# RWKV output made separately for prompt and samples, fillers redistributed, and first output-projection products issued earlier

## The diff under test

- `rw_out` is split: part 0 (prompt columns) runs right after the scan and before tile 2, part 1 (sample columns) after the sample states. Its last VectorE steps become a stage `rw_last`, for the prompt after tile 2. Tile 2's first score products now wait for part 0's square root.
- The sample masks XB, XV, XU get a second buffer, so that GpSimd makes those of the second pair of heads without waiting for the products of the first.
- Fillers: 4 more after each of tiles 0 and 1, several of 1 to 3 inside the sample states and both output parts; 5 instead of 11 before the second pair of heads, 8 and 3 instead of 16 after the variances. In all 60 instead of 42 before attention, and the same total.
- `ahead` issues the first 4, then 6 of the 8 products of the first unit of `w_out` before the last group sums are scaled, in the chunk order of `CHUNKS`; group 1 is scaled before `sgu` 1. It also issues all 8 products of the first unit of `ca_wo` ahead of the sample rows' transposes, and 3 products of block O_B+1 ahead of a norm, whose tiles 1 and 2 are taken apart.
- On the DMA queue the loads of blocks 15 and 16 go ahead of the store of the sample states, and two sample key blocks earlier between weight blocks.

```diff
 UNITS, LAST = linear_units()
+CHUNKS = {LAST[OUT_A - 1]: (0, 1, 2, 3, 6, 7, 4, 5)}
+GROUPS_OF = {4: (0, 1), 6: (3,), 8: (2,)}
 ADDS = ("w_out", "ca_wo")
 EVAC = []
 for _u in UNITS:
...
         [("lin", 0), ("mem_stat", None), ("lin", 1), ("lin", 2), ("mem_turn", None), ("lin", 3), ("rw_pre", None), ("rw_kk", None), ("rw_vec", None), ("rw_tile", 0), ("rw_tile", 1),
-         ("lf_input", None), ("rw_scan", None), ("lf", None), ("decays", None), ("rw_tile", 2), ("rw_sample", None),
-         ("rw_out", None), ("fill", 11), ("gsum", 0), ("attn", None), ("sgu_gate", None), ("gscale", (0, GA)),
+         ("lf_input", None), ("rw_scan", None), ("rw_out", 0), ("lf", None), ("decays", None), ("rw_tile", 2),
+         ("rw_last", 0), ("rw_sample", None), ("rw_out", 1), ("rw_last", 1), ("fill", 11), ("gsum", 0), ("attn", None),
+         ("sgu_gate", None), ("gscale", (0, GA)),
          ("gscale", (0, GB)), ("sattn_soft", None), ("sgu_norm", None), ("sattn", None), ("sgu", 0), ("gsum", 1),
-         ("sgu", 1), ("gsum", 3), ("sgu", 2), ("fill", 19), ("gsum", 2), ("gscale", (1, GA)), ("gscale", (3, GA)),
-         ("gscale", (2, GA))]
+         ("gscale", (1, GA)), ("sgu", 1), ("gsum", 3), ("sgu", 2), ("fill", 19), ("ahead", (OUT_A, 4)), ("gsum", 2),
+         ("gscale", (3, GA)), ("ahead", (OUT_A, 6)), ("gscale", (2, GA))]
         + [("lin", OUT_A), ("gscale", (1, GB)), ("lin", OUT_A + 1), ("gscale", (3, GB)), ("lin", OUT_A + 2), ("gscale", (2, GB))]
         + [("lin", OUT_A + 3), ("stat", (0, 1)), ("lin", OUT_B), ("part", 0), ("lin", OUT_B + 1)]
         + [("stat", (0, 2)), ("lin", OUT_B + 2), ("lin", OUT_B + 3), ("norm", (0, (1, 2))), ("stat", (0, 0))]
         + [("lin", Q_A + i) for i in range(4)] + [("norm", (0, (0,)))] + [("lin", Q_B + i) for i in range(4)]
         + [("scross_k", None), ("cross", None), ("scross_v", None)] + [("lin", O_A + i) for i in range(4)]
-        + [("stat", (1, 1)), ("lin", O_B), ("part", 1), ("lin", O_B + 1), ("stat", (1, 2)), ("norm", (1, (1, 2)))]
+        + [("stat", (1, 1)), ("lin", O_B), ("part", 1), ("ahead", (O_B + 1, 3)), ("stat", (1, 2)), ("norm", (1, (1,))),
+           ("lin", O_B + 1), ("norm", (1, (2,)))]
         + [("lin", HEAD_A[0]), ("score", (0, "A")), ("lin", O_C), ("lin", O_C + 1), ("first", 0), ("stat", (1, 0))]
         + [("lin", HEAD_A[1]), ("score", (1, "A")), ("lin", HEAD_A[2]), ("score", (2, "A"))]
         + [("residual", 1), ("norm", (1, (0,))), ("first", 1)]
...
         sp.dma_start(io["o_pwkv"], ST[:, 8, :, :]).then_inc(S.sem("out_sp"), 16)
+        for b in range(15, 17):
+            load_block(b)
         sp.wait_ge(*at("dve_rw", "swkv"))
         sp.dma_start(io["o_swkv"], NPr[:]).then_inc(S.sem("out_sp"), 16)
-        for b in range(15, 17):
-            load_block(b)
...
             load_block(b)
-        for i, b in enumerate((0, 2, 4, 6, 1, 3, 5, 7)):
+            if b > 25:
+                k = 2 * (b - 26)
+                sp.dma_start(MR[:, k, :], io["mk_s"][k]).then_inc(S.sem(f"mr{k}_in"), 16)
+        for i, b in enumerate((None, 4, 6, 1, 3, 5, 7, None)):
             load_block(Q_A + i)
-            sp.dma_start(MR[:, b, :], io["mk_s"][b]).then_inc(S.sem(f"mr{b}_in"), 16)
+            if b is not None:
+                sp.dma_start(MR[:, b, :], io["mk_s"][b]).then_inc(S.sem(f"mr{b}_in"), 16)
         for b in (0, 2, 1, 3, 4, 6, 5, 7):
             sp.wait_ge(*at("pe_mr", ("k", b % 2)))
             sp.dma_start(MR[:, b, :], io["mv_s"][b]).then_inc(S.sem(f"mr{b}_in"), 16)
...
-        def product(u, k):
+        def product(u, step):
...
             src = x_of_block(b)
-            if k == 0:
+            k = CHUNKS.get(u, range(KC))[step]
+            first, last = step == 0, step == KC - 1
+            if first:
                 if u == LAST[b - 1] or u == 0:
                     pe.wait_ge(S.sem(f"w{b % RING}_in"), 16 * (b // RING + 1))
                 if u == LAST[11]:
...
                 t0, m = TILES[t]
-                ins = mm(PS[0:m, u % 2, 0:nn], a[:, k, t0:t0 + m], w[:, 0:nn], start=k == 0, stop=k == KC - 1)
-            if k == KC - 1:
+                ins = mm(PS[0:m, u % 2, 0:nn], a[:, k, t0:t0 + m], w[:, 0:nn], start=first, stop=last)
+            if last:
                 ins.then_inc(*inc("pe_lin", ("unit", u + 1)))
+
+        begun = {}
+
+        def ahead(argument):
+
+            b, end = argument
+            if b == OUT_A:
+                for g in GROUPS_OF[end]:
+                    pe.wait_ge(*at("dve_gn", (g, GA)))
+            elif b == O_A:
+                pe.wait_ge(*at("dve_cx", ("o", len(CUNITS) - 1)))
+            for step in range(begun.get(b, 0), end):
+                product(LAST[b - 1], step)
+            begun[b] = end
...
                 pe.wait_ge(*at("dve_cx", "ys"))
-                pe.wait_ge(*at("dve_cx", ("o", len(CUNITS) - 1)))
             for u in range(LAST[b - 1] if b else 0, LAST[b]):
-                for k in range(KC):
+                for k in range(begun.pop(b, 0), KC):
                     product(u, k)
...
-        def headsum(src, bank, step):
+        def headsum(src, bank, step, span=(0, N)):
+            lo, hi = span
             for c in range(2):
-                ins = mm(PS[:, bank + c, 0:N], cst("headsum"), src[:, c, :], start=True, stop=True)
+                ins = mm(PS[:, bank + c, 0:hi - lo], cst("headsum"), src[:, c, lo:hi], start=True, stop=True)
             ins.then_inc(*inc("pe_rw", step))
...
             if t == 2:
-                pe.wait_ge(*at("dve_st", 7))
+                pe.wait_ge(*at("act_rw", ("yrs", 0)))
             for i, par, c, h, ph in heads():
                 ins = mm(PS[0:m, 2 + par, c * 2 * m:(c + 1) * 2 * m], bh[ph, c, t0:t0 + m],
                          KR[ph, c, 0:2, t0:t0 + m], start=True, stop=True)
...
                 ins.then_inc(*inc("pe_rw", ("mn", t, cc)))
+            gap(("mn", t), 4)
...
             for c in range(2):
-                gap(("x", c), 11)
+                gap(("x", c), (11, 5)[c])
                 pe.wait_ge(*at("pool_rw", ("x", c)))
                 pair = [(2 * c + par, slice(HD * par, HD * par + HD)) for par in range(2)]
                 for h, ph in pair:
-                    mm(PS[ph, 2 + c, :], WA[0:TS, 0, hs(h)], XB[:, :, ph], start=True, stop=True,
+                    mm(PS[ph, 2 + c, :], WA[0:TS, 0, hs(h)], XB[c][:, :, ph], start=True, stop=True,
                        skip_group_check=True)
                 for h, ph in pair:
-                    mm(PS[ph, 6 + c, :], TOK[0:TS, 2, hs(h)], XV[:, :, ph], start=True, stop=False,
+                    mm(PS[ph, 6 + c, :], TOK[0:TS, 2, hs(h)], XV[c][:, :, ph], start=True, stop=False,
                        skip_group_check=True)
+                gap(("xv", c), 2)
                 for h, ph in pair:
-                    ins = mm(PS[ph, 6 + c, :], TOK[0:TS, 1, hs(h)], XU[:, :, ph], start=False, stop=True,
+                    ins = mm(PS[ph, 6 + c, :], TOK[0:TS, 1, hs(h)], XU[c][:, :, ph], start=False, stop=True,
                              skip_group_check=True)
                 ins.then_inc(*inc("pe_rw", ("smn", c)))
             for c in range(2):
+                gap(("ss", c), 3)
                 pe.wait_ge(*at("dve_rw", ("smn", c)))
                 if c == 0:
                     pe.wait_ge(*at("act_rw", ("y0", 2)))
...
-        def rw_out():
-
-            pe.wait_ge(*at("dve_rw", ("smn", 1)))
-            for n in range(8):
-                for i, par, c, h, ph in heads():
-                    ins = mm(PS[ph, 2 + par, c * T + n * CH:c * T + (n + 1) * CH], ST[ph, n, c, :],
-                             YLT[ph, c, n * CH:(n + 1) * CH], start=True, stop=True, skip_group_check=True)
-            ins.then_inc(*inc("pe_rw", "yst"))
-            for b in range(B):
-                for i, par, c, h, ph in heads():
-                    ins = mm(PS[ph, 6 + par, c * TS + b * Q:c * TS + (b + 1) * Q], S0T[ph, b, c, :],
-                             YLT[ph, c, T + b * Q:T + (b + 1) * Q], start=True, stop=True, skip_group_check=True)
-            ins.then_inc(*inc("pe_rw", "yss"))
-            pe.wait_ge(*at("dve_rw", "swkv"))
-            pe.wait_ge(*at("dve_rw", "y"))
-            headsum(Y0, 4, "mean")
-            gap("ysq", 4)
-            pe.wait_ge(*at("act_rw", "ysq"))
-            headsum(t1, 2, "var")
-            gap("var", 16)
+        def rw_out(part):
+
+            if part == 0:
+                pe.wait_ge(*at("dve_st", 7))
+                for n in range(8):
+                    for i, par, c, h, ph in heads():
+                        ins = mm(PS[ph, 2 + par, c * T + n * CH:c * T + (n + 1) * CH], ST[ph, n, c, :],
+                                 YLT[ph, c, n * CH:(n + 1) * CH], start=True, stop=True, skip_group_check=True)
+                    if n % 4 == 3:
+                        gap(("yst", n), 1)
+            else:
+                pe.wait_ge(*at("dve_rw", ("smn", 1)))
+                for b in range(B):
```

(119 more changed lines are left out.)

## The computation

```python
pa, pb, pc, pd = jnp.split(rmsnorm(xp, norm_g[l, 0]) @ w_in[l], IN_SPLITS, axis=-1)
ya, s_fin, sh = rwkv7_mixer(pa, ...)          # the samples go the same way, from stored states
yb, kb, vb, lfb = fox_prompt(pb, b_f[l])
yc, _ = sgu(pc, *cp)
yd, kd, vd = dilated_prompt(pd, slopes)
xp = xp + merge_groups(ya, yb, yc, yd, out_g[l], w_out[l])
mk, mv = memory_kv(mem_prompt, ca_mem_g[l], ca_wk[l], ca_wv[l])
xp = xp + cross_attend(rmsnorm(xp, norm_g[l, 1]), ca_wq[l], ca_wo[l], mk, mv)
xp = xp + peer_ffn(rmsnorm(xp, norm_g[l, 2]), peer_wq[l], peer_keys[l], peer_u[l], peer_v[l])

def merge_groups(ya, yb, yc, yd, out_g, w_out):
    y = jnp.stack([ya, yb, yc, yd], axis=-2).astype(jnp.float32)
    y = y * lax.rsqrt(jnp.mean(y * y, axis=-1, keepdims=True) + NORM_EPS)
    return (y.reshape(y.shape[:-2] + (MIX_W,)) * out_g) @ w_out
```

## Where the time went without the edit

| | |
|---|---|
| median of 3 runs | 1236.27 us (1234.36 to 1239.31) |
| the profiled execution's own time | 1233.2 us |
| its span | 1231.4 us |
| TensorE matmuls busy | 1076.4 us (87%) |
| VectorE, ScalarE, GpSimd busy | 658.7, 445.9, 381.1 us |
| mean granted TensorE clock | 0.967 |
| HBM read, written | 396.92 MB, 5.42 MB |

### One profiled run, no edit

One profiled execution on the slowest core, in us unless ns is written; L12 is line 12 of the kernel. 1 busy time (PEld: TensorE's weight loads), 2 busy tenths in 40 slices (PEclk: granted clock), 3 DMA queues, 4 the chain that ended last, 5 costly groups with the idle time before them and its releaser, 6 DMA issues.

```text
span 1231.4 us, 13365 instructions
## 1 busy us (share of the span) xinstructions
PE 1076.4 (87%) x4630; PEld 612.7 (50%) x4630; DVE 658.7 (53%) x1697; ACT 445.9 (36%) x1264; POOL 381.1 (31%) x382
## 2 busy tenths in 40 slices
PE   7999999899899999899999999886877878887776
PEld 5777877676588668444544454332322322232111
DVE  2362232555420325765766576667666666667454
ACT  3232220333021311444534453445344443444343
POOL 0510003460000002344544445453543434344330
PEclk9999997899899999899999999999999999999989
DMA  8421032652687957999999999999999999999994
GB/s 323 138 103 35 35 108 77 259 199 87 271 326 317 376 207 259 427 426 428 426 426 428 426 426 427 427 426 427 427 426 428 427 425 428 426 427 427 426 427 179
DMA packets 62067, 403.74 MB, mean 328 GB/s; under 512 B 8560, under 2 KB 11568, under 8 KB 15408
## 3 DMA queue, kind: packets, MB, share of 16 engines
q0 software_dynamic: 43520, 306.24, 59.2%
q1 hardware_dynamic: 16176, 94.56, 19.9%
q10 hardware_dynamic: 2304, 2.10, 0.5%
HBM read 396.92 MB, written 5.42 MB: 327 GB/s over the span
## 4 chain that ended last, share of the span: by engine, by line
PE 54%; DMA 29%; ACT 8%; DVE 5%; issue 2%; POOL 1%; ACTq 0%; SPq 0%; POOLq 0%; DVEq 0%
PE ps L1166 18%; DMA near<-peer_uv,idx 16%; PE ps L654 13%; DMA far<-peer_uv,idx 11%; PE ps L662 9%; PE ps L762 2%; ACT dg L1491 1%; PE ps L1149 1%; ACT L1471 1%; ACT L1482 1%; DVE near L2068 1%; ACT wv L1486 1%; DMA W<-w_out 1%; DMA W<-ca_wq 1%; PE ps L1079 1%
## 5 line engine op out<-in xcount | busy, mean ns | idle before, releaser
L1166 PE MATMUL ps<-near,dg 128*128 128x512 f32 (+1 forms) x896 | 442.4, 622 | 76.8 <-ACT dg L1491 76.6
L2159 POOL DMA_INDIRECT near<-peer_uv,idx x224 | 246.9, 1102 | 418.5 <-PE ps L1166 305.6
L2068 DVE CUSTOM_DVE_ANT_0 near<-near,XN 128x1024 f32<-128x1024 f32 x206 | 252.2, 1224 | 136.1 <-DMA near<-peer_uv,idx 135.4
L1166 PEld LDWEIGHTS ps<-near,dg 128*128 128x128 f32 (+1 forms) x896 | 159.3, 189 | 291.4 <-ACT dg L1491 150.1
L654 PE MATMUL ps<-xT,W 128*128 128x288 f32 (+2 forms) x896 | 192.1, 355 | 3.8 <-DMA W<-ca_wq 1.8
L654 PEld LDWEIGHTS ps<-xT,W 128*128 128x128 f32 x896 | 149.2, 195 | 76.0 <-issue 56.7
L1482 ACT ACTIVATE gl<-act 128x1 f32<-128x1 f32 x288 | 58.1, 202 | 324.6 <-DVE act L2068 324.3
L1166 PE MATMUL ps<-far,dg 128*128 128x512 f32 (+1 forms) x256 | 125.3, 623 | 32.0 <-ACT dg L1491 32.0
L1491 ACT ACTIVATE dg<-const,wv 128x128 f32<-128x128 f32 (+1 forms) x288 | 113.0, 393 | 9.5
L1166 PEld LDWEIGHTS ps<-far,dg 128*128 128x128 f32 (+1 forms) x256 | 41.4, 176 | 115.9 <-ACT dg L1491 73.6
L2159 POOL DMA_INDIRECT far<-peer_uv,idx x64 | 64.9, 1015 | 85.6 <-PE ps L1166 79.6
(11 more groups left out here) (391 smaller groups left out, 1097.7 us busy)
## 6 DMA issues: line engine op xcount, KB each, us to landing
W<-w_in SPq DMA_DIRECT2D x11, 1024.0 KB, 4.9
W<-peer_wq SPq DMA_DIRECT2D x11, 1024.0 KB, 8.7
W<-w_out SPq DMA_DIRECT2D x8, 1024.0 KB, 5.8
W<-ca_wq SPq DMA_DIRECT2D x8, 1024.0 KB, 8.0
MR<-mk_s SPq DMA_DIRECT2D x8, 1024.0 KB, 10.3
MR<-mv_s SPq DMA_DIRECT2D x8, 1024.0 KB, 10.7
W<-ca_wo SPq DMA_DIRECT2D x8, 1024.0 KB, 5.2
W<-ca_wk SPq DMA_DIRECT2D x4, 1024.0 KB, 5.5
```

What stands on the lines that cost most here:

```text
L1166: ins = mm(PS[0:m, 2 + 2 * t + half, :], dg[:, n % DGS, 0:m], row(n)[:, D + half * 512:D + (half + 1) * 512], start=False, stop=False, ski ...
L2068: V.tensor_tensor_reduce(out=u, in0=u, in1=x, scale=1.0, scalar=0.0, op0=ALU.mult, op1=ALU.add, accum_out=M["act"][:, par, k:k + 1]).then_ ...
L2159: G.indirect_dma_start(row(n), None, io["peer_uv"], bass.IndirectOffsetOnAxis(ap=M["idx3"][:, it % 3, k:k + 1], axis=0))\
```

## Forecast, written ahead of the run

The prediction saw one chain, mostly TensorE's, to about 490 us, then gathers holding memory at 426 to 428 GB/s. Its terms summed to about minus 13.5 us, cut a little for a weight load: 1225 us, range 1216 to 1236.

## On the chip

Run time went down by 1.2%.

The kernel after takes 1219.0 us (median of 4 runs, 1217.2 to 1223.6) against 1235.3 us: a ratio of 0.9878, 95% interval 0.9855 to 0.9900. It is faster by 16.3 us, inside the range and past the 11 us forecast. The profiled execution is the slowest of the four (1223.6 us, span 1221.2), at a mean granted clock of 0.974 where the other three had 0.979 to 0.981, and the one before, at 1233.2 us, is faster than its median. So the two traces show 10.2 us of the gain.

What follows compares the result with a forecast made beforehand.

Steps and rivals of the forecast that it cites:

- What is won before the gathers moves the end by as much: Gather of expert rows after about 490 us: memory-bound to the last slice, so earlier savings should move the end equally.
- Tail minus 13: From sample-state products to finished RWKV output: 22.3 us falls to an estimated 9, with 32 sample columns left and fillers.
- prompt half plus 12: Prompt part of the RWKV output: it comes earlier, with eleven fillers and in-order waits in it, adding 12 us.
- masks minus 3: Sample masks in the RWKV stage: two mask buffers save 3 us.
- fillers plus 4: Sample part of the RWKV stage: fillers whose neighbour needs no wait add 4 us.
- Late gaps run empty: minus 6: Late filler gaps on the chain: eighteen products spent before attention leave them empty, with real waits there, saving 6 us.
- First output projection minus 5: Before the first output projection: six early products and the earlier group scale save about 5 us.
- cross attention and last projection minus 2.5: Cross-attention head and last projection: together they save 2.5 us.
- the load that I had named as a small cut: Weight load awaited by TensorE right behind the first projection block: a little taken off the forecast gain of 13.5 us.
- The slower end of 1243 us: Prompt fillers and waits delay the sample tile, tail shrinks less, weight loads take back projection gains: 1243 us; slower, chance 0.08.

## Review

### Why the time fell, and where the prediction was right and wrong

**The main cause.** Eighteen products of the memory's keys and values that TensorE used to do late, among the group sums, are done early, among the thin RWKV products, and the second mask buffer makes room for them. These two together, with the output unsplit and the projections as before, take 1225.2 us against 1236.1, a ratio of 0.9921 (0.9893 to 0.9948): two thirds of the 16.3 us. Neither was found to do it alone. The fillers without the second buffer took 1236.6 us (1.0018); the split and the second buffer without the new fillers took 1238.8 us (1.0033). With all of the RWKV part and no projection part the kernel took 1222.2 us (0.9895). No run has the second buffer alone, and the earlier load of blocks 15 and 16 is in all of these kernels, also in the two that gained nothing.

**Why they need each other.** With one buffer, GpSimd starts the second pair of heads' masks when the first pair's products are done, and makes masks for 5.6 us. The kernel before covers this with 11 fillers, but for 0.86 us. The change puts 6 of these elsewhere, which is only right when the masks are ready. With fillers moved and one buffer, TensorE stood still for 3.45 us, worked 4.55 of 8 us and then ran at 0.50, that is 1.2 GHz, for 10 us; with two buffers both stretches were full, at 1.00. Taking the second buffer out of the kernel with split and fillers brought the same 3.45 us and a cold stretch back, and 9.4 us.

**How it became time.** In the trace with fillers and masks alone, the RWKV output came no later (226.4 us against 228.4, where traces of the same code lie up to 3.0 us apart), with 18 more products done. What shrank is the stretch behind it, up to the residual's load, which waits for the fillers' results: 82.7 us against 90.8. All five kernels with the new filler places took 81.5 to 84.8 us for it, all three without them 90.8 to 95.8. Six of these products took 2.59 us where they stood late, so an estimate for eighteen is 7.8 us. The first projection block ended 5.0 us earlier (322.0 against 327.0), and the span was 7.9 us shorter (1223.5 against 1231.4).

**"What is won before the gathers moves the end by as much": right.** From the load of the peer weights on, each of the eight traces takes 761 to 762 us.

**"Tail minus 13, prompt half plus 12, masks minus 3, fillers plus 4": right in the sum of zero and near it in the parts, but blind to what the mask buffer carries.** In the full change the RWKV output came 0.4 us later (228.8 against 228.4). The tail, from the output's last state products to its end, took 10.3 us (218.4 to 228.7) instead of 22.3: minus 12. With the prompt half ahead of them the first masks started 9.4 us later (192.5 against 183.1), and from there to the tail the stage took 3.0 us more, where masks and fillers were to add 1. The 3 us for the mask buffer were the time by which the second pair's masks could start earlier (191.7 against 188.7 us) with the fillers as they were. With the new fillers it is worth more: without the split, adding the buffer brought 11.4 us (1236.6 to 1225.2), and with the split 9.4 us (1231.7 to 1222.2), since the thinner fillers open the wait and the clock falls behind it. The split, on top of fillers and masks, brought 3.0 us (1225.2 to 1222.2), and the intervals of these two ratios overlap.

**"Late gaps run empty: minus 6": right.** From the RWKV output to the residual's load the kernel before took 90.8 us, the full change 84.8 us.

**"First output projection minus 5, cross attention and last projection minus 2.5": too much by the medians, and the waits that take it back were mis-sized.** The whole projection part, alone in the kernel before, gave 2.3 us (1233.1 us, ratio 0.9987, 0.9973 to 1.0001, which holds no change). Alone, its early products wait for the residual, whose load waits for the fillers' results: it landed at 328.9 us, and TensorE stood still for 4.87 us. The prediction had no such wait. Within the full change the saving at the first block is there: from the last group scale to the end of that block it took 2.2 us instead of 6.8. Part of it goes to the load that I had named as a small cut: the fourth block's weights are asked for when the first block is done, at 320.2 us, and land at 331.2 us, with the memory at 427 GB/s between. TensorE waited 1.75 us for them, against 0.71 us before and nothing without the early products. On the medians the projection part adds 3.2 us to the rest of the change (1222.2 to 1219.0), and the intervals overlap. The two traces, counted from the last fillers ahead of which the programs are the same, up to the load of the peer weights, give it 5.5 us (174.3 to 168.8). How much of the 7.5 us it is worth stays open between these.

**The total.** I forecast 1225 us with 7.5 us of 13.5 from the projections. The total held in part by luck, since two errors went opposite ways: the RWKV part with its fillers brought 13.3 us instead of 6, and the projections 2 to 3 us on the medians. Of the 13.3 us the two traces show 9.3 (spans of 1222.1 and 1231.4 us); where the rest arises is not shown. The slower end of 1243 us, for which the prediction gives no sum, did not come: the prompt half delayed the first masks by 9.4 us, but the tail shrank by 12, and the weight load took back only a part of what the projections won.

**What was given back.** In the full change VectorE finishes the prompt output while GpSimd makes the masks. Groups by line in the kernel before, and after (busy us, mean ns of one at the end):

```profile
L1739 DVE TENSOR_SCALAR Y<-Y,cols 128x288 f32<-128x288 f32 x2 | 0.8, 426 | 0.0
...
L1741 DVE TENSOR_TENSOR Y<-Y,aa 128x576 f32<-128x576 f32 x1 | 0.8, 759 | 0.0
```

```profile
L1798 DVE TENSOR_SCALAR Y<-Y,cols 128x256 f32<-128x256 f32 x2 | 3.8, 1923 | 0.0
L1800 DVE TENSOR_TENSOR Y<-Y,aa 128x512 f32<-128x512 f32 x1 | 2.3, 2265 | 0.0
```

Smaller tiles take three to four and a half times as long, and each ends shortly after a mask operation does, as the timeline after shows:

```profile
198.50 1.93 POOL L2170 TENSOR_TENSOR XB<-TOK,const 32x1024 f32<-32x1024 f32 x1
...
200.40 1.93 POOL L2170 TENSOR_TENSOR XV<-TOK,const 32x1024 f32<-32x1024 f32 x1
...
200.62 2.27 DVE L1800 TENSOR_TENSOR Y<-Y,aa 128x512 f32<-128x512 f32 x1
...
202.92 2.27 DVE L1801 TENSOR_TENSOR YT<-Y,gg 128x512 f32<-128x512 f32 x1
```

The first of the two VectorE operations shown ends at 202.89 us, 0.56 us after the second mask's end at 202.33. With the split and the fillers but one mask buffer, GpSimd makes no mask at that moment (none from 198.0 to 202.2 us), and the same two operations take 0.69 us each:

```profile
198.50 0.69 DVE L1795 TENSOR_TENSOR Y<-Y,aa 128x512 f32<-128x512 f32 x1
199.23 0.69 DVE L1796 TENSOR_TENSOR YT<-Y,gg 128x512 f32<-128x512 f32 x1
```

The Trainium skill, page "SBUF — State Buffer", section "Who interferes with whom", says that a VectorE instruction with two SBUF inputs contends with a GpSimd instruction that reads SBUF, and calls the port pair that they share an exclusive lock; the traces agree, with 2.27 us against 0.69. In the full change VectorE thus took up the first pair's products, done at 203.56 us, only at 205.22 us. What this costs in the median stays open; no run isolates it.

**The clock.** In the kernel before TensorE was recorded busy for all of 203 to 209.5 us, with thin products, at 0.50; with the new fillers and the second mask buffer the thin products of that stage ran at 1.00 (200 to 210 us, 10.00 us busy). The Trainium skill, page "TensorE: Matmul & The Clock Gate", section "What's actually happening", knows two levels, half and full clock; the rows agree, with 0.50 and 1.00, and values between, as windows that hold both would show. The low clock did not vanish: with fillers and masks alone it stood at 0.50 from 228 to 236 us, at the start of attention, in the kernel before at 0.97 there (229 to 236 us).

### What to carry to other kernels

In this kernel filler work paid where TensorE would otherwise be thin or idle, since the place it left was on the chain. Before thinning the fillers in front of a wait, take the wait away, here by a second buffer. Test parts in pairs: two parts that each gained nothing gained 13 us together. Before moving products earlier, look at what the products behind them load, and who may start that load.

### What the hardware showed unexpectedly

A VectorE instruction's record includes its wait for GpSimd: the same 128x512 operation took 2.27 us beside GpSimd's masks and 0.69 us without them, and no idle time stands before it. The clock is not settled by the program alone: from 236 to 245 us the full change ran at 0.50, and the kernel without the projection part, which is the same program up to there, at 0.94.
